# A hybrid-mixer transformer layer: first projection tile by quarters, and six small moves

### What does this kernel compute?

```python
def token_mixer(x, w_in, b_forget, sinks, w_branch, w_gate, b_gate, w_out):
    ...
    (aq, ak, av, bq, bk, bv, cq, ck, cv, ciq, cik, ciw, dq, dk, dv, df) = jnp.split(x @ w_in, offsets, axis=-1)
    ...
    o_a, _, _ = banded_attention(heads(aq, A_HEADS), heads(ak, A_KV_HEADS), heads(av, A_KV_HEADS),
                                 slopes_a, A_WINDOW - 1, 1, sinks)
    o_b = dilated_attention(heads(bq, B_HEADS), heads(bk, B_HEADS), heads(bv, B_HEADS), slopes_b)
    o_c = dsa_attention(heads(cq, C_HEADS), ck, cv, ciq.reshape(b, L, IDX_HEADS, IDX_DIM), cik, ciw,
                        slopes_c, topk)
    o_d = forgetting_attention(heads(dq, D_HEADS), heads(dk, D_HEADS), heads(dv, D_HEADS), df + b_forget)
    branches = jnp.stack([o.reshape(b, L, BRANCH_WIDTH) for o in (o_a, o_b, o_c, o_d)], axis=2)
    proj = jnp.einsum('bsnk,nkd->bsnd', branches, w_branch)
    gates = jax.nn.sigmoid(x @ w_gate + b_gate).reshape(b, L, N_BRANCH, D_MODEL)
    merged = jnp.sum(gates * proj, axis=2)
    return merged @ w_out

# inside forgetting_attention
    c = jnp.cumsum(jax.nn.log_sigmoid(f_logit.astype(jnp.float32)), axis=1).transpose(0, 2, 1)
...
def conv_glu_ffn(x, w_up, w_ffn_gate, conv_w, conv_b, w_down):
    ...
    a = conv_b + sum(conv_w[j] * ap[:, j:j + L] for j in range(CONV_WIDTH))
    return (jax.nn.gelu(a) * (x @ w_ffn_gate)) @ w_down
```

### Which lines change?

- The first half (512 tokens) of the first projection tile is made as two quarters of 256 tokens. Each quarter waits for its own blocks, and takes the eight high by high matmuls, then the eight with the low x, then the eight with the low weight. TensorE turns six halves of blocks ahead of it, and two more after its first pass.
- ScalarE runs a one-column copy, which brings its table load, after issuing the loads of two blocks of x, and issues the next two when the first block has landed. It splits the first weight after four parts of x, where it was eight, and the second after eight.
- SyncE loads the first weight without waiting for a block of x, and its own blocks of x after the second block has landed.
- The scan of the forget gate follows the first index queries on VectorE. Its store, and the store of the first filler gate, are issued by SyncE where ScalarE issued them.
- The first weight of the last branch (C) is loaded ahead of the last gate tile.
- One sum of up weights is taken a step later in the first tile of the GLU, and ScalarE splits the last early operand of the down projection after one more weight.

```diff
--- before.py
+++ after.py
@@ -916,7 +916,22 @@
                 g = ring.n
                 dst = next_pair(tile)
                 use = tiles[tile].n
-                for s in range(0, SEQ, HALF):
+                if low_last:
+                    quarter = HALF // 2
+                    for c, at in enumerate((0, quarter)):
+                        for n, (w, a) in enumerate(((hi, x_hi), (hi, x_lo), (lo, x_hi))):
+                            if n == 0:
+                                pe.wait_ge(act_part, NTOK // 2 * (c + 1))
+                            elif n == 1:
+                                pe.wait_ge(x_taken, NTOK // 2 * (c + 1))
+                            elif c == 0:
+                                pe.wait_ge(lo_ready, g)
+                            for k in range(kt):
+                                nc.tensor.matmul(dst[0:cols, at:at + quarter], w[:, k, :], a[:, k, at:at + quarter],
+                                                 start=(n == 0 and k == 0), stop=(n == 2 and k == kt - 1))
+                            if n < 2 or c:
+                                yield
+                for s in range(HALF if low_last else 0, SEQ, HALF):
                     order = [(k, n) for k in range(kt) for n in range(3)]
                     if low_last:
                         order.sort(key=lambda kn: kn[1])
@@ -927,11 +942,9 @@
                         if arriving and s == 0 and n == 0:
                             pe.wait_ge(split_done, splits.next())
                         if low_last and (k, n) == (0, 0):
-                            pe.wait_ge(act_part, NTOK if s == 0 else 2 * NTOK)
+                            pe.wait_ge(act_part, 2 * NTOK)
                         elif low_last and (k, n) == (0, 1):
-                            pe.wait_ge(*((x_taken, NTOK) if s == 0 else (x_low, NTOK)))
-                        elif low_last and s == 0 and (k, n) == (0, 2):
-                            pe.wait_ge(lo_ready, g)
+                            pe.wait_ge(x_low, NTOK)
                         last = nc.tensor.matmul(dst[0:cols, s:s + HALF], w[:, k, :], a[:, k, s:s + HALF],
                                                 start=(i == 0), stop=(i == len(order) - 1))
                         if (i + 1) % (3 * every) == 0 and (s == 0 or i < len(order) - 1):
@@ -1154,15 +1167,13 @@
                                                        mid[:, t, k * P:(k + 1) * P], ident[:])
                         last.then_inc(x_turned, 1)
 
-                    for n in range(NTOK):
-                        turn_x(n)
                     first = [project_parts(k, act_hi, act_lo, low_last=k == 0) for k in range(2)]
-                    turned_half = NTOK
-                    for n, halves_of_rows in enumerate((0, 0, 1, 1, 1, 2, 1, 2)):
+                    turned_half = 0
+                    for n, halves_of_rows in enumerate((6, 2, 0, 1, 1, 1, 2, 1, 2)):
                         for _half in range(halves_of_rows):
                             turn_x(turned_half)
                             turned_half += 1
-                        next(first[n // 4])
+                        next(first[n >= 5])
                     again = iter(range(2 * NTOK, 3 * NTOK))
                     for tile in first:
                         for _part in tile:
@@ -1535,8 +1546,8 @@
                     src = down_dram[KFF + k, :, half_cols(DN_SUM[p])]
                 sp.dma_start(h_slot(n), src).then_inc(h_loaded[n % H_SLOTS], 16)
 
-            sp.wait_ge(x_loaded[0], 16)
             load_weights(ring_sources(STEPS[1])[0])
+            sp.wait_ge(x_loaded[1], 16)
             for t in range(4, NTOK):
                 sp.dma_start(mid[:, t, :], x[0, t * P:(t + 1) * P, :]).then_inc(x_loaded[t], 16)
                 if t == 4:
@@ -1553,6 +1564,8 @@
             for step in STEPS[3:]:
                 late = step[0] == "attn" and step[1] == D and 0 < step[2] < PAIRS - 1
                 if step[0] == "scores":
+                    sp.wait_ge(forget_set, 2)
+                    sp.dma_start(c_dram, prob[F_AT:P, 0, :]).then_inc(c_stored, 16)
                     sp.dma_start(gate_bias[:, :], b_gate[0].rearrange("(c p) -> p c", p=P),
                                  allow_slow_non_contiguous=True).then_inc(late_params, 16)
                 if step[0] == "heads":
@@ -1563,8 +1576,12 @@
                         forget_bias(0)
                         forget_bias(1)
                     for dt in range(GATE_HOMES, NKT):
+                        if step[1] == C and dt == NKT - 1:
+                            load_weights(ring_sources(("attn", C, 0))[0])
                         load_gate_tile(BRANCH_ORDER[BRANCH_ORDER.index(step[1]) - 1], dt)
                 for n, source in enumerate(ring_sources(step)):
+                    if step == ("attn", C, 0) and n == 0:
+                        continue
                     if step in (("q", B, 0), ("k", B, 0), ("v", D, 0), ("v", A, 0)):
                         continue
                     if n == 1 and late:
@@ -1577,6 +1594,9 @@
                     for k in range(2):
                         sp.wait_ge(lo_ready, ring_at["gates",] - 1 + k)
                         load_gate_raw(0, k)
+                        if k == 0:
+                            sp.wait_ge(filler_taken, 1)
+                            sp.dma_start(gates_dram[FILLER_GATES[0]], bias).then_inc(filler_stored[0], 16)
                     sp.wait_ge(pair_free[0], score_uses[0])
                     for k in range(2):
                         load_gate_raw(1, k)
@@ -1739,8 +1759,9 @@
                 elif i == 1:
                     act.wait_ge(filler_stored[0], 16)
                 nc.scalar.activation(buf, src[:, :], ACT.Sigmoid, bias=gate_bias_of(*FILLER_GATES[i])).then_inc(filler_taken, 1)
-                act.wait_ge(filler_taken, i + 1)
-                act.dma_start(gates_dram[FILLER_GATES[i]], buf).then_inc(filler_stored[i], 16)
+                if i > 0:
+                    act.wait_ge(filler_taken, i + 1)
+                    act.dma_start(gates_dram[FILLER_GATES[i]], buf).then_inc(filler_stored[i], 16)
 
             def x_sums_hi(p, k):
                 if p == 4:
@@ -1950,12 +1971,18 @@
 
             pt_released = released_chunks()
             for t in range(4):
+                if t == 2:
+                    act.wait_ge(ident_ready, 1)
+                    nc.scalar.activation(att[:, 0:1], ident[:, 0:1], ACT.Copy)
+                    act.wait_ge(x_loaded[0], 16)
                 act.dma_start(mid[:, t, :], x[0, t * P:(t + 1) * P, :]).then_inc(x_loaded[t], 16)
             for step in STEPS:
                 kind = step[0]
                 if kind == "x":
                     for n in range(2 * NTOK):
                         t, c = n // 2, n % 2
+                        if n == NTOK // 2:
+                            split_weights()
                         act.wait_ge(x_turned, n + 1)
                         part(act_hi[:, 4 * c:4 * c + 4, t * P:(t + 1) * P],
                              x_bank(n).rearrange("p (k t) -> p k t", k=4))
@@ -1964,8 +1991,8 @@
                             act.dma_start(forget[F_AT:P, :], b_forget[0].rearrange("(h a) -> h a", a=1)
                                           ).then_inc(params_loaded, 16)
                             act.dma_start(sink[:, :], sinks[0].partition_broadcast(P)).then_inc(params_loaded, 16)
-                        if n == 7:
-                            split_weights(2)
+                        if n == NTOK - 1:
+                            split_weights()
                     act.wait_ge(x_taken, 2 * NTOK)
                     for p in X_SUMS[:2]:
                         for k in range(4):
@@ -1977,9 +2004,6 @@
                     ahead()
                     if step[1] == 1:
                         nc.scalar.activation(att[:, 0:1], ident[:, 0:1], ACT.Sigmoid)
-                    if step[1] == 0:
-                        act.wait_ge(forget_set, 2)
-                        act.dma_start(c_dram, prob[F_AT:P, 0, :]).then_inc(c_stored, 16)
                 elif kind == "q":
                     src = pair_in(step[1] in (B, D))
                     for e in range(2):
@@ -2206,7 +2230,7 @@
                         if (n, p) in early_down:
                             split_down(early_down.index((n, p)))
                 elif kind == "down":
-                    for n in range(4, H_OPS):
+                    for n in range(4, H_OPS - 1):
                         if n >= 6:
                             split_h(n)
                         if n < DN_SLOTS:
@@ -2214,6 +2238,8 @@
                     for n in range(NDOWN):
                         if n + DN_SLOTS < NDOWN:
                             split_down(n + DN_SLOTS)
+                        if n == 0:
+                            split_h(H_OPS - 1)
                         if n + H_OPS < NDOWN:
                             split_h(n + H_OPS)
                         if n == 2 * KFF:
@@ -2460,6 +2486,9 @@
```

(9 more changed lines are left out.)

### Where does the old version spend its time?

One profiled execution on the slowest core, in us unless ns is written; L12 is line 12 of the kernel. 1 busy time (PEld: TensorE's weight loads), 2 busy tenths in 40 slices (PEclk: granted clock), 3 DMA queues, 4 the chain that ended last, 5 costly groups with the idle time before them and its releaser, 6 DMA issues.

```text
span 2073.9 us, 29066 instructions
## 1 busy us (share of the span) xinstructions
PE 2050.6 (99%) x10346; PEld 1718.8 (83%) x10346; DVE 1542.0 (74%) x2571; ACT 988.2 (48%) x1779; POOL 969.2 (47%) x824
## 2 busy tenths in 40 slices
PE   9999999999999999999999999999999999999998
PEld 7788888888888888888888888888788888888887
DVE  8679998677677666688786666768877777775668
ACT  5543333366563565654755666423433433344540
POOL 4287776133332332234533333625765556555651
PEclk9999999999999999999999999999999999999999
DMA  4233333310105111132022000431666655558862
GB/s 133 72 112 103 110 112 102 62 31 21 31 11 193 42 51 42 41 122 73 30 72 82 21 21 13 157 146 62 190 199 182 205 178 174 161 195 312 279 208 92
DMA packets 199103, 230.57 MB, mean 111 GB/s; under 512 B 25896, under 2 KB 149800, under 8 KB 198960
## 3 DMA queue, kind: packets, MB, share of 16 engines
q1 hardware_dynamic: 196048, 218.72, 33.9%
q10 hardware_dynamic: 2912, 10.00, 1.3%
HBM read 167.31 MB, written 61.37 MB: 110 GB/s over the span
## 4 chain that ended last, share of the span: by engine, by line
PE 89%; DVE 4%; issue 2%; POOL 1%; ACT 1%; DMA 1%; SPq 0%; ACTq 0%; DVEq 0%
PE pair L951 14%; PE pair L1387 14%; PE pair L1251 9%; PE obank L1387 6%; PE obank L1045 5%; PE pair L935 5%; PE chunk L1024 5%; PE pair L1416 4%; PE pair L1346 4%; PE obank L1251 4%; PE pair L996 3%; PE pair L997 3%; PE pair L1297 2%; PE chunk L1416 2%; PE obank L1416 2%
## 5 line engine op out<-in xcount | busy, mean ns | idle before, releaser
L2244 POOL TENSOR_TENSOR w_lo<-w_raw,w_hi 128x1024 fp32r<-128x1024 f32 x58 | 148.2, 2556 | 257.1 <-ACT w_hi L1692 257.1
L1715 ACT ACTIVATE pt_hi<-chunk 128x512 fp32r<-128x512 f32 (+1 forms) x272 | 150.6, 554 | 167.2 <-PE chunk L1024 165.2
L2661 DVE TENSOR_TENSOR pt_lo<-chunk,pt_hi 128x512 fp32r<-128x512 f32 (+1 forms) x272 | 173.4, 638 | 75.4 <-ACT pt_hi L1715 69.7
L2299 POOL TENSOR_SCALAR prob<-prob,att 128x256 f32<-128x256 f32 (+4 forms) x172 | 120.5, 709 | 192.1 <-DVE att L2597 191.9
L951 PE MATMUL pair<-act_hi,w_hi 128*128 128x512 f32 x432 | 186.3, 431 | 0.8 <-DVE heads L2602 0.5
L951 PE MATMUL pair<-act_hi,w_lo 128*128 128x512 f32 x432 | 169.9, 393 | 0.0
L951 PE MATMUL pair<-act_lo,w_hi 128*128 128x512 f32 x432 | 169.3, 392 | 0.0
L2477 DVE TENSOR_SCALAR_CACHE_REDUCE o_top<-score,stat 128x384 uint8<-128x384 f32 (+1 forms) x186 | 167.5, 942 | 0.7
L1045 PE MATMUL obank<-pt_hi,heads 128*128 128x256 f32 (+1 forms) x568 | 148.6, 285 | 0.9 <-DVE pt_lo L2661 0.9
L1045 PE MATMUL obank<-pt_lo,heads 128*128 128x256 f32 (+1 forms) x568 | 138.1, 280 | 0.0
L1824 ACT ACTIVATE prob<-prob,att 128x257 f32<-128x257 f32 (+6 forms) x172 | 120.6, 702 | 35.0 <-DVE att L2587 33.7
(11 more groups left out here) (491 smaller groups left out, 6031.2 us busy)
## 6 DMA issues: line engine op xcount, KB each, us to landing
down_sums<-dn_sums SPq DMA_DIRECT2D x40, 512.0 KB, 6.1
w_raw<-in_w_in SPq DMA_DIRECT2D x33, 512.0 KB, 4.7
w_raw<-in_w_gate SPq DMA_DIRECT2D x22, 512.0 KB, 5.0
gates<-o_t SPq DMA_DIRECT2D x22, 512.0 KB, 3.2
up_raw<-in_w_up SPq DMA_DIRECT2D x22, 512.0 KB, 4.8
gate_raw<-in_w_ffn_gate SPq DMA_DIRECT2D x22, 512.0 KB, 6.0
hidden<-gelu_s SPq DMA_DIRECT2D x22, 512.0 KB, 3.3
dn_raw<-down_sums SPq DMA_DIRECT2D x44, 256.0 KB, 4.0
```

Of the source, the lines that this page charges most:

```text
L1715: nc.scalar.activation(dst, src, func, **kw).then_inc(act_part, 1)
L2299: nc.gpsimd.tensor_scalar(prob_slot(br, u)[:, 0:n], prob_slot(br, u)[:, 0:n], att_stat(3, u), 1.0, ALU.mult, ALU.mult).then_inc(prob_ready, 1)
L2661: nc.vector.tensor_tensor(pt_lo[:, n % PT_SLOTS, 0:m], t[:, 0:m], pt_hi[:, n % PT_SLOTS, 0:m].bitcast(F32), ALU.subtract).then_inc(chunk_f ...
```

### What were the times without the change?

| | before |
|---|---|
| median time, us | 2074.19 (2074.11 to 2074.42) |
| profiled execution, us | 2075.71 |
| its span, us | 2073.9 |
| TensorE busy | 2050.6 us, 99% |
| TensorE weight load busy | 1718.8 us, 83% |
| VectorE busy | 1542.0 us, 74% |
| ScalarE busy | 988.2 us, 48% |
| GpSimd busy | 969.2 us, 47% |
| mean granted TensorE clock | 0.998 |

### Faster or slower?

The edit cost 0.56% of the run time.

| | before | after |
|---|---|---|
| median time, us | 2074.42 (2074.11 to 2074.87) | 2086.42 (2085.14 to 2088.79) |
| ratio | | 1.0056, 95% interval 1.0045 to 1.0068 |
| span of the profiled execution, us | 2073.9 | 2084.6 |
| TensorE busy, us | 2050.6 | 2051.8 |

A forecast was written before the change was run, and what follows sets the result against it. The prediction took TensorE, busy 99% of the span, to bound the kernel. From 2074.2 us it took off 2.3 (head), 0.5 (scan) and 0.4 (other small moves) for 2071.0 us, range 2069.0 to 2073.2.

The forecast's parts named there:

- TensorE bounds the kernel: Whole kernel: TensorE is busy 99% of the span, so only its idle gaps, clock and instruction count move the end.
- The strongest way to a slower kernel: Head: late x blocks leave several gaps, the clock falls longer, extra matmuls run at half clock; about 2076 us, slower 0.03.
- The head gains 2.3 us: First projection tile: earlier weight and quarter-token start bring the second tile from 19.83 to about 17.3 us; 2.3 us taken.
- the gap and the half clock: First projection tile before: a 1.71 us wait for the split weight, then clock 0.50 from 12 to 15 us; about 3.5 us.
- The price of the extra matmuls: First projection tile: 24 more matmuls, 256 wide at 280 ns against 392 ns for 512, cost 0.3 us more.
- The second tile meets its low weight: Second projection tile: its low weight, ready only at 17.62 us before and hardly sooner after, is the new limit.
- Moving the scan removes the 0.5 us wait: Index queries: the 2.29 us scan leaves the path in front of them, removing TensorE's 0.48 us wait; 0.5 us gain.
- the old distance behind TensorE: Second query tile: after the scan's move, VectorE reaches it about as far behind TensorE as before; no separate size.
- The other small moves: Filler store, last branch's earlier weight, weight sum and down split touch waits of 0.2 to 0.5 us each; 0.4 us together.

### Why was the prediction wrong?

The prediction was 2071.0 us, and the kernel takes 2086.4 us. The measured outcome has one main cause: SyncE issues its transfers in program order, and the change put a store that waits for the forget gate's scan ahead of three gate-weight loads. SyncE's queue stood still for 40.0 us, the first of these loads went out at 53.86 us where it was 17.65 us, and TensorE waited 11.8 us for the weight's low part and then needed 2.5 us more for the next fifteen matmuls, most of them at half clock. With this one move made alone on the kernel before, it took 2085.08 us beside 2074.51 us; with the whole change kept and only the store put behind the loads, it took 2073.90 us.

The account, from the two traces, compares when TensorE starts the same matmul in both. The changed kernel is 1.5 us ahead at 51.55 us, just before the wait (53.01 us before). It loses 11.3 us there (a wait of 11.8 us in place of one of 0.5 us for the index queries) and 2.5 us more on the matmuls behind it. It wins back 0.5 us among the index scores and 0.9 us at the start of the up stage, where two waits of the kernel before are gone, and 0.3 us in the down stage. With 0.1 us of small shifts these make 10.7 us, the difference of the spans. The medians differ by 12.0 us, because the profiled execution before took 2075.71 us, 1.3 us more than its median of 2074.42 us. The two waits, among TensorE's in the kernel before, are these:

```profile
PE obank L1387 <- issue: 0.8, 1, 0.8
PE pair L1213 <- ACT prob L2037: 0.5, 1, 0.5
```

Step by step:

- *TensorE bounds the kernel, so gaps, clock and instruction count decide.* This held; what was missing was a new gap. This is the step that failed: the prediction looked at the scan and at the other moves, and gave the move of the forget gate's store to SyncE no term at all, nor what SyncE had behind it. That term measured 10.6 us alone and 12.5 us in the whole change. The diff shows the wait, the list of SyncE's issues shows three weight loads after it, and the scan's end at 52 us stood in the profile before. Those three facts give a load issued at about 53 us against a need at 54 us. With the 5.0 us from issue to landing that the profile before has for such a load, and 3.6 us for its two splits (1.06 and 2.56 us), an estimate would have given 61.6 us, a wait of more than 7 us. It was 64.36 us.
- *The strongest way to a slower kernel is late blocks of x in the head, for 2076 us.* The wrong rival. TensorE did wait for blocks, 1.1 and 0.5 us, where it had waited 0.3 and 0.2 us, and the clock did not fall in the profiled execution.
- *The head gains 2.3 us, since the gap and the half clock cost 3.5 us.* This was mis-sized. The half clock before was seen in one execution, and not in the trace of the kernel before with only the store moved, which has the same head and a gap of 1.63 us; so it was no steady cost. Without it the old head starts the second tile at 18.92 us and not at 19.83 us. The first quarter started at 10.11 us rather than at 9 us, since the second block landed late and the weight's split ended at 10.05 us. The price of the extra matmuls was sized well: the 48 matmuls of 256 columns took 6.06 us of TensorE's time, where the 24 of 512 columns took 5.79 us at full clock, 0.3 us less. The new head reached the second tile at 18.04 us. Alone on the kernel before it measured a ratio of 1.0007 (0.9998 to 1.0017): no gain.
- *The second tile meets its low weight at 17.6 us.* Near: it was ready at 17.47 us, and the tile started at 18.04 us, after it and without a wait.
- *Moving the scan removes the 0.5 us wait.* It did, and where the gate weight comes in time it made another: with the store behind the loads, TensorE waited 0.93 us for the second index queries; with the store on ScalarE it waited 2.38 us. That VectorE would reach them at the old distance behind TensorE was wrong, because the scan took 3.96 us and not 2.29 us in these two kernels.
- *The other small moves give 0.4 us.* Undersized: the traces show 1.4 us. The filler's store gives 0.5 us: the wait of 0.5 us among the index scores stands in the three traces where ScalarE issues that store, and in none of the three where SyncE does. The weight sum gives 0.9 us: the wait of 0.8 us at the start of the up stage is there and gone in the same traces. Neither move was tried alone. The down split has no steady worth: against the kernel before, the down stage took 0.3 us less, 0.2 us less and no less in the three kernels with it, and 0.3 us less and 0.5 us more in two without it. The earlier weight of the last branch shows nothing: the changed kernel is 11.9 us behind before that branch and after it.

What the issue order does is also a rule of the Trainium skill: "DMA: Bandwidth & Descriptors", section "Anatomy of one DMA" (it describes GpSimd's path, and says this of DMA engines at large), says that any semaphore wait happens on the issuing sequencer before dispatch and that the DMA engines never wait themselves. The trace agrees: the DMA share was 0.00 from 50 to 52 us, with three loads still to be issued.

What stays open is why the changed kernel without its fault is no faster than the kernel before by the timed ratios, 0.9999 (0.9989 to 1.0008), though its one profiled execution is 2.4 us shorter than that of before. About 1.3 us of the difference is that the profiled execution before was a long one (it took 2075.71 us, against a median of 2074.42 us). The rest lies within the scatter, which both kernels have: 2072.68 to 2076.70 us without the fault, 2073.35 to 2077.26 us for the kernel before. The clock goes with part of it. Of ten executions with the new head alone, seven with a mean granted clock of 0.999 took 2074.20 to 2076.89 us, two with 0.998 took 2077.12 and 2077.25 us, and one with 0.997 took 2078.76 us. So the full clock of the new head in four profiled executions does not show that it holds in every one. Where in the kernel it fell in the others is not on record.

### What carries over to other kernels?

Moving a transfer to another engine's queue moves its wait too: list what that queue issues behind it, when each of those is needed, and when the awaited event comes. A store that waits for a late result belongs behind every load that is already free to go. And a clock drop seen in one profiled execution is not yet a saving: look for it in a second one before it enters a sum.

### What did the runs show of the hardware?

The scan reads two tensors from SBUF. It lasted 2.29 us when it started with GpSimd idle (four traces), even where GpSimd began a weight split before its end (before: the scan from 49.70 us, the split from 51.62 us), and 3.96 us when it started 0.57 us after such a split (two traces). The timeline of the kernel with the store behind the loads, 49 to 62 us:

```profile
50.01 2.38 POOL L2271 TENSOR_TENSOR w_lo<-w_raw,w_hi 128x1024 fp32r<-128x1024 f32 x1 [5.57 <-ACT w_hi L1713]
...
50.58 3.96 DVE L2493 TENSOR_TENSOR_SCAN prob<-aux,prob 32x1024 f32<-32x1024 f32 x1
```

The split ends at 52.39 us and the scan at 54.54 us, 2.15 us later: nearly a whole scan after the split, as if the scan had first waited for it. The Trainium skill's "SBUF — State Buffer", section "SBUF: two separate sides", says that a VectorE operation with two SBUF inputs and a GpSimd operation that reads SBUF exclude each other, and that the one that starts first keeps the shared ports for its whole instruction. By that rule, the traces agree where the split started first, and where the scan started first it kept its 2.29 us; no run here changed this pairing alone.

The clock fell after a gap of 1.71 us in one execution and did not after one of 1.63 us in another; after the long gap of the changed kernel it was 0.50 in the stretch from 64 to 68 us and full in the one from 70 us. "TensorE: Matmul & The Clock Gate" in the Trainium skill, in "What's actually happening", has an idle array at 1.2 GHz, half rate; these rows agree with the level.
